# The second gate's modulation units summed on VectorE during the output projection

### What is the reference?

```python
mod = silu(c) @ w_ada + b_ada          # c (1, 2048), w_ada (2048, 6*2048)
shift1, scale1, gate1, shift2, scale2, gate2 = split(mod, 6)
h = rms_norm(x, norm1_g) * (1 + scale1) + shift1          # x (1, 256, 2048)
p = h @ w_in                                              # w_in (2048, 4096)
y_conv = conformer_conv(p[:, :1024], p[:, 1024:2048], ...)  # GLU, causal conv of 31 taps, LayerNorm, silu
y_ssm  = s5_ssm(p[:, 2048:3072], p[:, 3072:], ...)          # diagonal SSM scan, gelu * sigmoid
y = concat(rms_norm(y_conv, g_c), rms_norm(y_ssm, g_s)) @ w_out
x = x + gate1 * y
h = rms_norm(x, norm2_g) * (1 + scale2) + shift2
x = x + gate2 * hier_moe(h)   # top-1 of 4 groups, top-2 of its 8 experts, SwiGLU, D_EXPERT 512
return rms_norm(x, final_norm_g)
```

### Which lines change?

Stage B keeps 48 modulation units. The 16 units of w_ada for gate2 are loaded among the w_out units of stage C and stay in their slots: VectorE scales each by its column of silu(c) and adds the slot of the one before (`roll`), and TensorE adds up the partitions of the last slot with one product against ones. The units for gate1, shift2 and scale2 are spread anew over the steps (none or one in the first 20, four in the last eight), a side slot is added in the middle of every projection unit, so that a step has three in place of two, and the places of the side jobs are given anew. The waits for free slots follow, and the copy and store of gate2 move back behind the output projection.

```diff
-A_UNITS, B_UNITS, C_UNITS, D_UNITS = 36, 92, 16, 48
+A_UNITS, B_UNITS, C_UNITS, D_UNITS = 36, 76, 32, 48
 def ada_in_step(g):
-    if g < 20:
-        return 2 if g % 2 else 1
-    return 5 if g in (25, 26) else 4
+    if g < 8:
+        return g % 2
+    return 1 if g < 20 else 4
-DRIVE_AT = [0, 3, 6, 9, 25, 28, 31, 35]
-READ_AT = [5, 9, 13, 17, 31, 35, 38, 58]
-SUM_AT = [49, 51, 54]
+DRIVE_AT = [1, 3, 9, 15, 37, 44, 50, 55]
+READ_AT = [8, 14, 20, 26, 49, 55, 60, 85]
+SUM_AT = [74, 76, 80]
...
+        C_LIST = []
+        for m in range(16):
+            C_LIST.append(("out", m))
+            if 5 <= m < 13:
+                C_LIST += [("gate2", 2 * (m - 5)), ("gate2", 2 * (m - 5) + 1)]
...
+            def slot_free(n):
+                last = n - RING
+                if last in GATE2_AT:
+                    i = GATE2_AT.index(last)
+                    if i < KD - 1:
+                        sp.wait_ge(rolled, i + 2)
+                    else:
+                        sp.wait_ge(gate2_summed, 1)
+                elif last >= 0:
+                    sp.wait_ge(consumed, consumed_by(last))
...
-            def chunk_unit(n, it, u):
+            def chunk_unit(n, it, u, middle):
                 s = arrived(n)
                 for kk in range(4):
+                    if kk == 2:
+                        middle()
...
-                    side(2 * g)
-                    chunk_unit(n, i, k)
-                    side(2 * g + 1)
+                    side(3 * g)
+                    chunk_unit(n, i, k, lambda: side(3 * g + 1))
+                    side(3 * g + 2)
...
-            out_units([0])
-            out_units([1, 2])
-            side(58)
-            out_units([3, 4])
+            out_units([0, 1])
+            side(85)
+            out_units([2, 3])
             channel_sum(3)
-            out_units([5, 6, 7])
+            out_units([4, 5, 6, 7])
...
             logits(1)
+            s = arrived(GATE2_AT[KD - 1])
+            pe.wait_ge(rolled, KD)
+            pe.wait_ge(x1_ready, 6)
+            for j in range(4):
+                last = mm(ps[32 * j:32 * j + 32, 3, :], ones[:, 0:32], ring[:, s, j * N:(j + 1) * N], start=True, stop=True)
+            last.then_inc(gate2_summed, 1)
+            pe.drain().then_inc(ada_done, 1)
             out_units([14, 15])
...
+            def roll(first, last):
+                for i in range(first, last):
+                    n, unit = GATE2_AT[i], ring[:, GATE2_AT[i] % RING, :]
+                    dve.wait_ge(landed[n % RING], 16 * (n // RING + 1))
+                    if i == 0:
+                        V.tensor_scalar(unit, unit, ccol[:, 0:1], None, ALU.mult).then_inc(rolled, 1)
+                    else:
+                        dve.wait_ge(rolled, i)
+                        V.scalar_tensor_tensor(unit, unit, ccol[:, i:i + 1], ring[:, GATE2_AT[i - 1] % RING, :], ALU.mult,
+                                               ALU.add).then_inc(rolled, 1)
...
+            roll(0, 6)
             dve.wait_ge(ab_turned, 1)
...
+            residual(0)
+            roll(6, 10)
+            residual(1)
...
+            roll(10, 13)
+            residual(2)
+            roll(13, KD)
+            residual(3)
```

More of the change, by code:

```diff
@@ L83, in ada_in_step @@
 def ada_in_step(g):
-    if g < 20:
-        return 2 if g % 2 else 1
-    return 5 if g in (25, 26) else 4
+    if g < 8:
+        return g % 2
+    return 1 if g < 20 else 4
 ADA_FIRST = [sum(ada_in_step(x) for x in range(g)) for g in range(STEPS_B + 1)]
-PART_END = [next(g for g in range(STEPS_B) if ADA_FIRST[g + 1] >= KD * (n + 1)) for n in range(4)]
-DRIVE_AT = [0, 3, 6, 9, 25, 28, 31, 35]
-READ_AT = [5, 9, 13, 17, 31, 35, 38, 58]
-SUM_AT = [49, 51, 54]
+PART_END = [next(g for g in range(STEPS_B) if ADA_FIRST[g + 1] >= KD * (n + 1)) for n in range(3)]
+DRIVE_AT = [1, 3, 9, 15, 37, 44, 50, 55]
+READ_AT = [8, 14, 20, 26, 49, 55, 60, 85]
+SUM_AT = [74, 76, 80]
 def side_jobs(slot):
@@ L355, in trunk @@
         x_again = sem("x_landed_again")
+        rolled = sem("gate2_units_added")
+        gate2_summed = sem("gate2_sum_read")
         out_done = sem("out_chunk_done")
@@ L430, in trunk, with consumed_by @@
             + [(3, q) for q in range(4)]
+        C_LIST = []
[3 more added lines that the diff above has]
+                C_LIST += [("gate2", 2 * (m - 5)), ("gate2", 2 * (m - 5) + 1)]
+        assert len(C_LIST) == C_UNITS
+        C_BASE = A_UNITS + B_UNITS
+        OUT_AT = [C_BASE + C_LIST.index(("out", m)) for m in range(16)]
+        GATE2_AT = [C_BASE + C_LIST.index(("gate2", i)) for i in range(KD)]
+        CONSUMED = C_BASE + 16
+        def consumed_by(n):
+            return n + 1 - sum(x < n for x in GATE2_AT)
         OUT_BANKS = [(0, 1), (4, 5), (2, 3), (0, 1)]
@@ L440, in _ @@
                 sp.dma_start(xr[:, t, :], a["x"][0, t * P:(t + 1) * P, :]).then_inc(x_landed[t], 16)
+            def slot_free(n):
[8 more added lines that the diff above has]
+                    sp.wait_ge(consumed, consumed_by(last))
             def start(n, dst, src):
-                if n >= RING:
-                    sp.wait_ge(consumed, n - RING + 1)
+                slot_free(n)
                 sp.dma_start(dst, src).then_inc(landed[n % RING], 16)
@@ L464, in _ @@
                     start(n, unit, w_ada[k, :, c0:c0 + D])
-            for m in range(C_UNITS):
-                n = A_UNITS + B_UNITS + m
+            for x, (kind, m) in enumerate(C_LIST):
+                n = C_BASE + x
+                if kind == "gate2":
+                    start(n, ring[:, n % RING, :], w_ada[m, :, 5 * D:6 * D])
+                    continue
                 c, q = C_ORDER[m]
@@ L480, in _, with job_units @@
                       w_out[:, 4 * q:4 * q + 4, c * N:(c + 1) * N])
-            def job_units(j, e0):
+            def job_units(j, e0, first=False):
                 for m, (stage, pr, u, x) in enumerate(JOB_ORDER):
@@ L486, in job_units @@
                     e = e0 + (2 * pr + x)
-                    sp.wait_ge(consumed, j * D_UNITS + (D_BASE + m - RING + 1))
+                    if first and m < RING:
+                        slot_free(D_BASE + m)
+                    else:
+                        sp.wait_ge(consumed, j * D_UNITS + (CONSUMED + m - RING + 1))
                     if stage < 2:
@@ L493, in job_units @@
                     sp.dma_start(ring[:, s, :], src).then_inc(landed[s], 16)
-            with sp.Fori(0, NB) as j:
+            job_units(0, 0, True)
+            with sp.Fori(1, NB) as j:
                 job_units(j, j * BE)
@@ L799, in out_units @@
                     c, q = C_ORDER[m]
-                    s = arrived(A_UNITS + B_UNITS + m)
+                    s = arrived(OUT_AT[m])
                     src, k0 = (uT, 4 * q - 8) if q >= 2 else (conv, 4 * q)
@@ L803, in out_units @@
                         pe.wait_ge(chunk_stored, 16)
-                        pe.wait_ge(ada_copied, 12)
+                        pe.wait_ge(ada_copied, 11)
                         pe.wait_ge(yc_ready, CT_)
@@ L1189, in ada_copy @@
                     act.wait_ge(col_done, 8)
-                nc.scalar.copy(modrow[:, :], ps[:, 2, :]).then_inc(ada_copied, 1)
+                nc.scalar.copy(modrow[:, :], ps[:, 2 if n < 3 else 3, :]).then_inc(ada_copied, 1)
             def keep_chunk(it):
@@ L1231, in _ @@
                     ada_copy(PART_END.index(g))
-                side(2 * g)
+                side(3 * g)
+                side(3 * g + 1)
                 if g % 4 == 3:
                     keep_chunk(g // 4)
-                side(2 * g + 1)
-                if g == 14:
+                side(3 * g + 2)
+                if g == 25:
                     act.wait_ge(parts_ready, 1)
                     act.dma_start(col(gate_dram[0]), mod[:, 2, :]).then_inc(gate_stored, 16)
-            side(58)
+            side(85)
             act.wait_ge(gate_stored, 16)
@@ L1249, in _ @@
             A(stat[:, 1, :], ps[:, 7, 0:T], ACT.Sqrt, bias=eps[:, :]).then_inc(sum_kept, 1)
-            act.wait_ge(parts_ready, 4)
-            act.dma_start(col(gate_dram[1]), mod[:, 5, :]).then_inc(gate_stored, 16)
             def turned(n, h):
@@ L1283, in _ @@
                     permute_x1(2)
+            ada_copy(3)
             square_x1(3)
@@ L1288, in _ @@
             permute_x1(3)
+            act.wait_ge(parts_ready, 4)
+            act.dma_start(col(gate_dram[1]), mod[:, 5, :]).then_inc(gate_stored, 16)
             act.wait_ge(logits_done, 1)
@@ L1416, in _ @@
             diagonal(4)
-            columns(0)
             diagonal(5)
             diagonal(6)
+            z_tiles(0)
             diagonal(7)
-            z_tiles(0)
             pool.wait_ge(z_ready, 2)
             gp_.memset(mean_w, 1.0 / CH).then_inc(sum_consts, 1)
+            columns(0)
             columns(1)
             columns(2)
-            columns(3)
             pool.wait_ge(side_done, QUADS)
@@ L1431, in _ @@
```

(29 more changed lines are left out.)

### What does the profiler show before the change?

One profiled execution on the slowest core, in us unless ns is written; L12 is line 12 of the kernel. 1 busy time (PEld: TensorE's weight loads), 2 busy tenths in 40 slices (PEclk: granted clock), 3 DMA queues, 4 the chain that ended last, 5 costly groups with the idle time before them and its releaser, 6 DMA issues.

```text
span 1542.9 us, 18923 instructions
## 1 busy us (share of the span) xinstructions
PE 1440.0 (93%) x7448; PEld 663.8 (43%) x7448; DVE 516.6 (33%) x934; ACT 159.7 (10%) x254; POOL 116.3 (8%) x112
## 2 busy tenths in 40 slices
PE   4989999999999979999999999999999999999967
PEld 2556777665544443333333333343343343343311
DVE  4236989969553041121121121121121111111105
ACT  3140100000411120000000010010010010010001
POOL 1000048012000045000000000000000000000000
PEclk9799999999999989999999999999999999999989
DMA  9999878689958339999999999999999999999991
GB/s 318 384 389 405 314 272 305 246 311 415 399 195 316 123 121 381 420 421 421 422 422 422 422 422 422 421 422 422 423 422 422 423 421 422 422 422 422 422 420 70
DMA packets 111009, 565.47 MB, mean 367 GB/s; under 512 B 10632, under 2 KB 10816, under 8 KB 52656
## 3 DMA queue, kind: packets, MB, share of 16 engines
q1 hardware_dynamic: 108368, 560.02, 90.4%
q10 hardware_dynamic: 2592, 4.78, 1.0%
HBM read 562.62 MB, written 2.13 MB: 366 GB/s over the span
## 4 chain that ended last, share of the span: by engine, by line
PE 55%; DVE 12%; DMA 12%; PEld 8%; issue 8%; PEldq 3%; SPq 1%; ACT 1%; POOL 0%; DVEq 0%; ACTq 0%
PE ps L927 20%; PE ps L961 15%; DMA ring<-in_exp_w_down 10%; PE ps L899 8%; PE ps L981 6%; DVE arena L1666 6%; PEld ps L730 4%; PEld ps L819 2%; PE ps L517 2%; DMA ring<-in_w_ada 1%; PE ps L819 1%; DVE arena L1636 1%; PEldq L823 1%; PEldq L735 1%; PE ps L533 1%
## 5 line engine op out<-in xcount | busy, mean ns | idle before, releaser
L927 PE MATMUL ps<-ring,arena 128*64 128x512 f32 x2048 | 458.3, 594 | 11.7 <-DMA ring<-in_exp_w_up 8.1
L927 PEld LDWEIGHTS ps<-ring,arena 128*64 128x64 f32 x2048 | 154.7, 137 | 288.0 <-issue 286.2
L961 PE MATMUL ps<-ring,arena 128*64 128x512 f32 x1024 | 245.1, 602 | 24.7 <-issue 11.9
L730 PE MATMUL ps<-arena,ring 128*128 128x256 f32 x896 | 200.8, 383 | 0.1
L730 PEld LDWEIGHTS ps<-arena,ring 128*128 128x128 f32 x896 | 168.4, 190 | 42.2 <-issue 20.9
L961 PEld LDWEIGHTS ps<-ring,arena 128*64 128x64 f32 x1024 | 71.9, 138 | 167.3 <-issue 159.0
L1869 DVE TENSOR_TENSOR arena<-arena,ps 128x512 f32<-128x512 f32 x72 | 49.5, 688 | 277.6 <-PE ps L981 262.9
L899 PE MATMUL ps<-arena 128*64 128x256 f32 x1024 | 124.2, 387 | 6.4 <-issue 3.8
L819 PE MATMUL ps<-ring,arena 128*128 128x512 f32 x256 | 111.4, 594 | 1.3 <-ACT arena L1203 1.3
L1843 DVE TENSOR_SCALAR arena<-ps,mod 128x256 f32<-128x256 f32 x64 | 34.8, 544 | 228.8 <-PE ps L899 228.8
L981 PE MATMUL ps<-arena 128*64 128x512 f32 x448 | 106.6, 596 | 2.9 <-issue 1.9
(11 more groups left out here) (262 smaller groups left out, 725.8 us busy)
## 6 DMA issues: line engine op xcount, KB each, us to landing
ring<-in_exp_w_gate SPq DMA_DIRECT2D x128, 1024.0 KB, 19.8
ring<-in_exp_w_up SPq DMA_DIRECT2D x128, 1024.0 KB, 18.6
ring<-in_exp_w_down SPq DMA_DIRECT2D x128, 1024.0 KB, 22.5
ring<-in_w_ada SPq DMA_DIRECT2D x96, 1024.0 KB, 14.2
ring<-in_w_in SPq DMA_DIRECT2D x32, 1024.0 KB, 11.5
ring<-in_w_out SPq DMA_DIRECT2D x16, 1024.0 KB, 14.2
arena<-in_x SPq DMA_DIRECT2D x2, 1024.0 KB, 7.3
arena<-in_x SPq DMA_DIRECT2D x1, 2048.0 KB, 10.4
```

The lines of the kernel that those rows point to most:

```text
L730: last = mm(ps[:, j // 2, (j % 2) * T:(j % 2 + 1) * T], ring[:, s, kk * N + j * P:kk * N + (j + 1) * P], hT[:, k, :], start=(k == 0 and j ...
L927: last = mm(ps[64 * x:64 * x + 64, stage, :], xT[:, k, slot:slot + SLOTS], ring[:, s, kk * N:(kk + 1) * N], start=(k == 0), stop=(k == KD ...
L961: last = mm(ps[half, 2 + n, :], hidT[pr][:, u, half], ring[:, (m + x) % RING, n * N:(n + 1) * N], start=(u == 0), stop=(u == 3), skip_grou ...
```

### What were the times without the change?

| | before |
|---|---|
| median of 3 runs | 1540.58 us (1540.08 to 1542.13) |
| the profiled execution | 1544.64 us, span 1542.9 us |
| mean granted TensorE clock | 0.978 |
| TensorE busy | 1440.0 us (93%) |
| VectorE busy | 516.6 us (33%) |
| DMA | 565.47 MB, mean 367 GB/s |

### What was predicted before the run?

The prediction took TensorE as the limit before routing and transfers as the bound in the experts' half. Its terms, -14 + 2 + 1 = -11 and some 1 us more from side jobs, gave -12: 1528.5 us, range 1523 to 1535.

### Did it help?

The kernel needs nearly the same time, 0.33% less.

| | before | after |
|---|---|---|
| median of 9 runs each | 1541.80 us (1540.08 to 1544.42) | 1536.88 us (1536.10 to 1538.03) |
| the profiled execution's time, its span | 1544.64 us, 1542.9 us | 1537.50 us, 1535.7 us |

The ratio is 0.9967, with a 95% interval of 0.9957 to 0.9977: 4.9 us or 0.33% faster, where 12 us were forecast.

The account below looks back on a forecast made before the run.

Parts of the forecast that it names:

- the mechanism that was forecast: Before routing: 16 fewer modulation units shorten TensorE's work, VectorE follows, and the gain comes off the end; 12 us.
- 16 modulation units less are worth 14.0 us of TensorE, 14 of the units ahead of the second convolution's input: Before routing, TensorE the limit: 0.875 us of stream per unit, 14.0 us for 16; two behind VectorE's second input wait.
- VectorE can follow, since it waits 18.5 us for convolution input, so both convolutions start about 13 us earlier: At VectorE's two waits for convolution input, 13.3 us in the longer: both convolutions can start about 13 us earlier.
- Behind the convolution some 2 us are lost to waits ahead of the norm sums: Behind the second convolution: TensorE waits some 2 us more at the first and second norm sums; 2 us taken off.
- The sum: Whole kernel: -14 + 2 + 1 = -11 us, some 1 us more from side jobs' better places, -12.
- The 16 passes on VectorE are hidden, at 2.29 us each: Output projection: 16 passes over 128x2048, 37 us, hidden in VectorE's 66 us idle ahead of and between residuals.
- The added transfers fit; one column sum costs about 1 us: Output projection: 40 us of added transfers fit at queue share 0.36; TensorE's column sum and drain cost about 1 us.
- Every microsecond before routing comes off the end: Experts' half, bound by transfers starting in earnest when routing ends: every microsecond saved in earlier stages shortens the kernel equally.

Follow-up runs that it names:

- the run with 47.32 us: Kernel after the change, with gate1's column extraction put ahead of the second tile product and the eighth skip diagonal; 1526.22 us, ratio to the kernel before 0.9901.

### Why was the prediction wrong?

**Main cause.** The gain that the change makes up to the second convolution is lost again to a queue on GpSimd: TensorE stands for 11.46 us behind a GpSimd operation that takes 46.38 us where it took 0.60. With one block of GpSimd's work (`columns(0)`, which takes gate1's row apart) put ahead of that operation (`diagonal(7)`, the eighth skip diagonal), and nothing else touched, the kernel took 1526.22 us for 1536.88: 10.7 us. The 4.9 us that were measured come from the last job, where the change moved TensorE's code to a place at which one stop fewer is made; with that place restored by 240 empty instructions the changed kernel took 1543.65 us, 1.5 us more than before (1542.15). So the gain that was measured is luck; the mechanism that was forecast had no part in it.

- *16 modulation units less are worth 14.0 us of TensorE, 14 of the units ahead of the second convolution's input.* Right: TensorE's busy time fell by 14.2 us, from 1440.0 to 1425.8. The row it was read from gives 3.64 us for four units, 0.91 and not 0.875 each, 14.6 us for the 16. The second convolution starts at 318.01 us for 330.02, 12.0 us earlier, against "about 13".
- *VectorE can follow, since it waits 18.5 us for convolution input, so both convolutions start about 13 us earlier.* Right for the second: VectorE's wait fell to 2.6 us. The first one came only 1.3 us earlier (210.15 for 211.41), since VectorE had waited no more than 5.20 us ahead of it.
- *Behind the convolution some 2 us are lost to waits ahead of the norm sums.* This is the step that failed. The sum held only waits of TensorE on VectorE. The wait that came was on ScalarE and GpSimd: TensorE can't start on scale2 until the row of shift2 is copied out, ScalarE can't copy until GpSimd has taken gate1's row apart, and the change puts that behind the eighth diagonal. The diagonal starts 3 us after the convolution does (320.99 for 318.01) and is held for 46.38 us, to its end, where it took 0.60 us before. It cost a stop of 11.46 us and 1.6 us more for the products behind it (5.23 us for 3.64). With the extraction moved ahead the three norm sums wait for 2.66 us, as before (2.63 us), so even the 2 us that the sum did hold weren't lost there. The first gather of tokens then came at 549.21 us, 12.5 and 10.5 us ahead of two traces of the kernel before (561.66 and 559.71 us), which is the size of the forecast.
- *The rows to see it by were there.* The full diff moves the extraction behind the diagonal and the seventh side read, which the diagonal waits for, behind the unit that lets the convolution start. The trace of the kernel before shows an earlier diagonal, at 218.58 us, taking 42.19 us under the first convolution, and one of 0.60 us outside it. The prediction named no row of GpSimd.
- *The 16 passes on VectorE are hidden, at 2.29 us each.* Right. They take 36.5 us in all (1.28 for the first, 35.3 for the other fifteen), and VectorE still waits 36.7 us around the residuals.
- *The added transfers fit; one column sum costs about 1 us.* Right. The output projection up to the first gather takes 139.7 us for 138.6.
- *Every microsecond before routing comes off the end.* Right where TensorE's code lies alike: the stretch from the first gather to the end is 975.0 to 975.3 us in the change and three kernels made from it with the same count of TensorE's instructions, with gathers between 549.21 and 563.74 us. But it is 981.2 us in both traces of the kernel before. The sum had no term for those 6 us.

**What the 6 us are.** In the last job, behind the loop over the jobs, TensorE stops for 6.5 to 6.8 us with nothing to wait for, and in the kernel before a second time, for 3.53 us, behind two product records. The second stop and the slower products around it (7.22 us for 4.99, with a granted clock of 0.51 in the window from 1474 to 1486 us) make up most of the 6 us. The change takes 60 products out of TensorE's code; each leaves two records of products and two of weight loads, so 240 instructions. The kernel before with 16 empty instructions more has no second stop and took 1538.17 us for 1542.15; the kernel after with 240 more has it again, behind the same two records. So the count of instructions ahead of the place decides, not the data. That it is a fetch of code the traces bear out: inside the second stop, in the window from 1481.1 to 1484.5 us, the instruction queue moves one packet of 0.02 MB, and another inside the first; over the whole span it moved 34 packets in the three traces with the second stop and 33 and 32 in those without, though the one with 33 has 16 instructions more than the kernel before. The first stop is one compare-and-branch of TensorE's sequencer, 6.31 us before and 6.05 us after, that of the `If` behind the loop, whose body is skipped; the loop's own branches took at most 0.26 us. The Trainium skill, page "Runtime: NRT & Kernel Launch", section "Instruction fetch mechanics", states that code is fetched in blocks of 16 KiB, 256 instructions, and that a taken branch out of the window stops the engine for a fetch. The trace agrees as to the branch, with those 6.31 us, and as to the block: 240 instructions less and 16 more are the same place in a block of 256, and both took the second stop away.

**What the hold is.** Every diagonal and every first step of an extraction that started while VectorE streamed the convolution's two-input passes ended only when the passes did: diagonals of 42.19, 46.38 and 47.32 us, first steps of 8.29 and 18.13 us, each to within 1 us of the end of the convolution, though VectorE ran 120 separate instructions. Beside the one-input passes such a first step got through in 1.21 us. It is no rule without exception: the last, short steps of an extraction that was already under way, 128x16 elements in 0.29 and 0.32 us for 0.22, got through in the first 1.5 us of the two-input passes. The Trainium skill, page "SBUF — State Buffer", section "SBUF: two separate sides", states that VectorE and GpSimd share a port pair as an exclusive lock, taken by a VectorE operation with two SBUF inputs and held for the whole instruction. The trace agrees that two-input passes block GpSimd; the time held is longer than by that rule, 120 instructions of 0.40 us and not one.

**What stays open.** What lets the short steps through and not the diagonal, which starts as early (0.75 us into the two-input passes in the run with 47.32 us), no run separates: their size, or that they followed at once on other GpSimd work. Nor was a GpSimd operation without SBUF inputs tried under the convolution. Moving gate2 with most of the other units left in their places took 1539.41 us, 1.8 us under before, and its last stretch is 6.1 us shorter for the code's sake, so it loses 4 us up to routing. The output projection started 3.3 us earlier there (419.70 for 423.02) and then took 144.0 us for 138.6 to the first gather. Of these 5.4 us, 2.40 are a wait ahead of the last read, 1.7 slower products behind it (17.58 us for 15.93) and about 1 the column sum. How much the other spacing of the units did was not measured by itself.

### What carries over to other kernels?

When work is taken off the engine in front, follow the order of every other engine's queue to the next thing that the front engine needs, the idle ones too: an engine that is busy for 10% of the span held it for 11 us here, through one operation that started 3 us into the wrong work of another engine. Look for the longest and the shortest of one operation on GpSimd in the trace (0.60 and 42.19 us here); the difference points to what it must not meet. And for a change of a third of a per cent, compare the stretch that the change doesn't touch: if it moved too, shift the code by some empty instructions before the gain is credited to the change.

### What did the runs show of the hardware?

- A GpSimd operation of 0.60 us took 46.38 us when it started under a row of 120 back-to-back two-input VectorE passes; the end of one pass and the start of the next didn't let it in. Short steps of 128x16, behind other GpSimd work, got through the first such passes in 0.29 and 0.32 us.
- GpSimd's work beside one-input VectorE passes slowed them: four passes took 2.81 us for 1.38.
- After an idle stretch of 11.46 us TensorE took 5.23 us for products that take 3.64; the granted clock was 0.50 from 366 to 374 us, 0.78 from there to 376 us and 1.00 behind.
- A compare-and-branch of TensorE that skips the body of an `If` took 6.0 to 6.3 us in six kernels and 7.36 us in a seventh; inside it the instruction queue moved one packet, in the seventh two.
- 16 empty instructions at the start of TensorE's program made the kernel 4.0 us faster; 240 made another 6.8 us slower. In each one stop of 3.5 us, almost 1.5 ms later, went or came.
- Two traces of the same kernel differ by 1.9 us by the end of stage A and then run alike to within 0.1 us to the end.
